# A routed expert layer: rows gathered and put back by 0/1 matrix products instead of through DRAM

## The edit

The scatter, the sorted list in DRAM, the second turn of the rows, the store of each expert's result and the gather are gone. In their place each window selects its own rows and returns its own results by products with matrices of zeros and ones, or of zeros and gate weights:

- A window's slots are numbered from 32 times its number, so `SLOTS` replaces `POS`: every expert starts at a multiple of 32. VectorE compares the slots with the window's 32 numbers (`EQ`, `OH`, 128 tokens by 32 for each of 4 token tiles).
- `gather()`: 16 products of `OH` with `N2R` give the 32 rows, 256 values in each of four column groups. VectorE turns them in 32x32 blocks straight from PSUM and adds the shift (`rows_in`).
- The middle turn on TensorE (L520) becomes a VectorE block transpose; w1 and w3 are read in contiguous stretches and the permutation moves to VectorE's multiply.
- `combine`: `WT` (32 slots by 512 tokens, four copies, one for each 32 partitions) holds the gate weight where a slot is a token's. Eight products, 32 rows by 128 outputs by 512 columns, give all 1024x512 values of this window's contribution, and VectorE adds each to `xT`. Window w puts back the results of window w-1. The first four go to banks 1, 3, 4, 6 right behind the w1/w3 products, the other four to 7, 1, 3, 4 behind the gather.
- Two VectorE instructions over 512 columns and an addition make the next `WT`, and `next_choice` the next `OH`.
- The slot and weight of every token go over DRAM once (four small writes and one read spread to 128 partitions) to become rows; VectorE waits for that before its first window.
- The router takes the group's maximum with reductions over all four token tiles at once instead of `max` and `max_index` per tile, and makes the counts of all tiles in four wide products.
- The angle tables are made between windows 7 and 8 on VectorE, their sines on ScalarE between windows 9 and 10. The five small position loads move from ScalarE's queue to GpSimd's.
- The second block's loads in `ring` no longer wait for the gather.

The diff, cut:

```diff
-TURN_ORDER = (0, 7, 1, 2, 3, 4, 5, 6)
+TURN_ORDER = (0, 2, 4, 6, 1, 3, 5, 7)
+COMBINE_BANKS = (1, 3, 4, 6, 7, 1, 3, 4)
+LAST_BANKS = (0, 7, 1, 3, 4, 5, 6, 2)
...
@@ sp_moe
+            sp.wait_ge(S("slots_turned"), 1)
+            by_block = slots_d.rearrange("c (b i) -> b c i", i=WIN)
+            for b in range(NT):
+                sp.dma_start(by_block[b], PWT[WIN * b:WIN * b + 16, :]).then_inc(S("slots_moved"), 16)
+            sp.wait_ge(S("slots_moved"), 16 * NT)
+            sp.dma_start(TAIL[:, 4096:6144], slots_d.rearrange("c t -> (c t)").rearrange("(o n) -> o n", o=1).to_broadcast([P, 2048])) \
+                .then_inc(S("slots_moved"), 16)
@@ pool_moe
-            for k in range(TOPK):
-                for t in range(NT):
-                    pool.indirect_dma_start(
-                        out=sorted_d, out_offset=bass.IndirectOffsetOnAxis(ap=POS[:, 4 * k + t:4 * k + t + 1], axis=0),
-                        in_=N2R[:, t, :], in_offset=None).then_inc(S("scattered"), 16)
...
-                    pool.dma_start(y_d[window(start, i), :].rearrange("r (t c) -> t r c", c=256), YO).then_inc(S("y_stored"), 16)
...
-                pool.indirect_dma_start(out=YG[:, n, :], out_offset=None, in_=y_d[0:NASG, :],
...
@@ pe_moe
+            def gather():
+                for t in range(NT):
+                    for j in range(4):
+                        m = mm(PS[WIN * j:WIN * j + WIN, 5, 0:256], OH[:, t, :], N2R[:, t, 256 * j:256 * j + 256], t == 0, t == NT - 1)
+                m.then_inc(S("g_mm"), 1)
+
+            def combine(i, bank):
+                k = TURN_ORDER[i]
+                r = slice(WIN * (k // 2), WIN * (k // 2) + WIN)
+                return mm(PS[:, bank, :], YO[r, P * (k % 2):P * (k % 2) + P], WT[r, :], True, True)
...
-                                m = mm(v3(PS[WIN * j:WIN * j + WIN, 0, 0:2 * P], P), XW[b][:, k, :],
-                                       w13[:, :, k, j::4], k == 0, k == KD - 1)
+                                m = mm(v3(PS[WIN * j:WIN * j + WIN, 0, 0:2 * P], P), XW[:, k, :],
+                                       w13[:, :, k, P * j:P * j + P], k == 0, k == KD - 1)
                         m.then_inc(S("h_mm"), 1)
-                        pe.wait_ge(S("ht_ready"), CREDIT + w + 1)
-                        pe.transpose(PS[:, 1, 0:P], HR, ident[:, :]).then_inc(S("ht_turned"), 1)
+                        pe.wait_ge(S("wt_ready"), w + 1)
+                        pe.wait_ge(S("yo_act"), w + 1)
+                        pe.wait_ge(S("evac_b"), CREDIT + w)
+                        for n in range(4):
+                            m = combine(n, COMBINE_BANKS[n])
+                        m.then_inc(S("comb_a"), 1)
+                        pe.wait_ge(S("hts_ready"), w + 1)
...
                         m.then_inc(S("y_part"), 1)
+                        pe.wait_ge(S("oh_ready"), w + 2)
+                        gather()
+                        pe.wait_ge(S("evac_a"), CREDIT + w + 1)
+                        for n in range(4, KD):
+                            m = combine(n, COMBINE_BANKS[n])
+                        m.then_inc(S("comb_b"), 1)
...
@@ act_moe
-            act.dma_start(POSI, a["positions_2"].to_broadcast([P, T])).then_inc(S("pos_landed"), 16)
...
+            def window_step(w):
+                act.wait_ge(S("h_mm"), CREDIT + w + 1)
+                act.activation(HS, PS[:, 0, 0:P], ACT.Silu).then_inc(S("hs_ready"), 1)
+                act.wait_ge(S("comb_b"), w + 1)
+                act.wait_ge(S("y_part"), CREDIT + w + 1)
+                act.activation(YO, PS[:, 2, 0:256], ACT.Copy).then_inc(S("yo_act"), 1)
@@ dve_moe
+            def rows_in(n, step):
+                dve.wait_ge(S("g_mm"), n)
+                dve.transpose(out=XW, in_=PS[:, 5, 0:256].rearrange("p (i k) -> p k i", k=KD)).then_inc(S("window_step"), 1)
+                dve.wait_ge(S("window_step"), step)
+                dve.tensor_tensor(XW, XW, SHIFT[:, :, None].to_broadcast([P, KD, WIN]), ALU.add).then_inc(S("xw_ready"), 1)
+            def add_chunk(i, bank):
+                k = TURN_ORDER[i]
+                return dve.scalar_tensor_tensor(out=xT[:, k, :], in0=PS[:, bank, :], scalar=MOD[:, 40 + k:41 + k],
+                                                in1=xT[:, k, :], op0=ALU.mult, op1=ALU.add)
+            def window_step(w):
+                dve.wait_ge(S("hs_ready"), w + 1)
+                dve.tensor_tensor(HR.rearrange("p (k c) -> p k c", k=4), HS.rearrange("p (c k) -> p k c", k=4),
+                                  PS[:, 0, P:2 * P].rearrange("p (c k) -> p k c", k=4), ALU.mult).then_inc(S("window_step"), 1)
+                dve.wait_ge(S("window_step"), 4 * w + 3)
+                dve.transpose(out=HT, in_=HR).then_inc(S("hts_ready"), 1)
+                dve.wait_ge(S("comb_a"), w + 1)
+                for n in range(4):
+                    m = add_chunk(n, COMBINE_BANKS[n])
+                m.then_inc(S("evac_a"), 1)
+                rows_in(w + 2, 4 * w + 4)
+                dve.wait_ge(S("comb_b"), w + 1)
+                for n in range(4, KD):
+                    m = add_chunk(n, COMBINE_BANKS[n])
+                m.then_inc(S("evac_b"), 1)
+                for k in range(TOPK):
+                    m = dve.scalar_tensor_tensor(out=(WT0, WT)[k], in0=ROWS[:, k, :], scalar=PCW, in1=ROWS[:, TOPK + k, :],
+                                                 op0=ALU.is_equal, op1=ALU.mult)
...
+                dve.tensor_tensor(WT, WT, WT0, ALU.add).then_inc(S("wt_ready"), 1)
+                next_choice(w + 2, 4 * w + 6)
...
+            dve.wait_ge(S("slots_moved"), 16 * NT + 16)
+            with dve.Fori(0, TABLES_DVE) as w:
+                window_step(w)
             dve_tables(dve)
...
+            with dve.Fori(TABLES_DVE, total) as w:
+                window_step(w)
```

More of the change, by code:

```diff
@@ L361, in table, with window_count @@
             return eng.value_load(TAB[0:1, bass.ds(NEXP * row + e, 1)], min_val=lo, max_val=hi)
-        def window(start, i):
-            return bass.ds(nc.s_assert_within(start + WIN * i, 0, NASG, skip_runtime_bounds_check_because="its rows are its expert's"), WIN)
-        ROW_START, ROW_NWIN, ROW_BEFORE, ROW_END = range(4)
+        ROW_NWIN, ROW_BEFORE, ROW_END = range(3)
         MAXW = NEXP + NASG // WIN
+        TABLES_DVE, TABLES_ACT = 8, 10
+        def window_count(eng):
+            return table(eng, ROW_END, NEXP - 1, NEXP, MAXW)
         def sp_moe(sp):
@@ L481, in pe_moe @@
[L481 to L497 removed]
+            place(PS[:, 5, 0:4 * NEXP], above[:, :], CNT, True)
@@ new lines, in pe_moe @@
+            for s_ in range(NT - 1):
+                n = NT - 1 - s_
+                place(v3(PS[:, 5, NEXP * (s_ + 1):4 * NEXP], NEXP), ones[:, :], CNT[:, s_, None, :].to_broadcast([P, n, NEXP]), False)
+            pe.wait_ge(S("vector_milestone"), AFTER["windows_ready"] + 1)
+            nw = NWC[0:NEXP, 0:1].to_broadcast([NEXP, P])
+            place(v3(PS[:, 5, 0:4 * NEXP], NEXP), nw, above[0:NEXP, None, 0:NEXP].to_broadcast([NEXP, NT, NEXP]), False, True) \
+                .then_inc(S("router_product"), 1)
@@ L539, in pe_moe @@
+            pe.wait_ge(S("yo_act"), total + 1)
+            pe.wait_ge(S("n2_rows"), 8)
+            for n in range(KD):
+                combine(n, LAST_BANKS[n]).then_inc(S("comb_last"), 1)
             pe_second(pe, mm, stats)
         def act_moe(act, squares_done, root):
-            act.wait_ge(S("rstd_used"), 3)
-            act.dma_start(POSI, a["positions_2"].to_broadcast([P, T])).then_inc(S("pos_landed"), 16)
-            for j in range(4):
-                act.dma_start(PCOL[32 * j:32 * j + 32, :], a["inv_freq"].rearrange("(f o) -> f o", o=1)) \
-                    .then_inc(S("pos_landed"), 16)
@@ L698, in dve_moe @@
-            total = table(dve, ROW_END, NEXP - 1, 1, MAXW)
-            dve.wait_ge(S("y_part"), CREDIT + total)
-            dve.wait_ge(S("y_stored"), 16 * total + 16)
-            dve.memset(SPARE[:, 2:3], 0.0).then_inc(S("vector_milestone"), 1)
-            for t in range(NT):
-                dve.wait_ge(S(f"gathered{t}"), 16 * TOPK)
-                link(dve.tensor_scalar(YG[:, t, :], YG[:, t, :], WTS[:, 0, t:t + 1], None, ALU.mult))
-                dve.scalar_tensor_tensor(out=YG[:, t, :], in0=YG[:, NT + t, :], scalar=WTS[:, 1, t:t + 1],
-                                         in1=YG[:, t, :], op0=ALU.mult, op1=ALU.add).then_inc(S("moe_rows"), 1)
+            dve.transpose(out=PWT, in_=PW).then_inc(S("slots_turned"), 1)
@@ L902, in sp_second @@
                             sp.wait_ge(S("y_part"), CREDIT + last_ring)
-                        elif L == 0:
-                            for t in range(NT):
-                                sp.wait_ge(S(f"gathered{t}"), 16 * TOPK)
                     i = SLAB2 + j
```

254 lines of the change are left out of this document (96 added, 158 removed).

## What the kernel has to compute

```
gp = softmax(xt @ w_grp + b_grp);  g_p, g_idx = top_k(gp, 1)          # 8 groups
el = (xt @ w_er + b_er).reshape(t, 8, 8)[own group]                   # 8 experts of that group
ep = softmax(el);  e_p, e_loc = top_k(ep, 2);  e_p = e_p / sum(e_p)
weights = g_p * e_p;  e_glob = g_idx * 8 + e_loc                      # 2 experts of 64 per token
for every (token, expert):  y = (silu(x @ w1[e]) * (x @ w3[e])) @ w2[e]     # w1, w3: 1024x512, w2: 512x1024
moe[token] += weight * y
h = h + g2 * moe
```

## Baseline

| | us |
|---|---|
| median of 3 runs (3091.29 to 3113.51) | 3098.37 |
| span of the profiled execution | 3092.5 |
| start of the first expert product | 925.3 |
| first expert load that the loop itself issues | 943.8 |
| landing of the last expert's w1 and w3 | 1881.1 |
| first addition to `xT` after the loop | 1916.8 |

### Profiler output for the unedited kernel

One profiled execution on the slowest core, in us unless ns is written; L12 is line 12 of the kernel. 1 busy time (PEld: TensorE's weight loads), 2 busy tenths in 40 slices (PEclk: granted clock), 3 DMA queues, 4 the chain that ended last, 5 costly groups with the idle time before them and its releaser, 6 DMA issues.

```text
span 3092.5 us, 42087 instructions
## 1 busy us (share of the span) xinstructions
PE 2606.2 (84%) x15133; PEld 1583.0 (51%) x15134; DVE 1268.4 (41%) x2259; ACT 720.8 (23%) x1358; POOL 697.2 (23%) x707
## 2 busy tenths in 40 slices
PE   7998999999957666666666665999989999998998
PEld 3445444777842222222222222667558877655687
DVE  3557599437550000000000003772474548245544
ACT  3118012003131111111111111222453113144420
POOL 1006011225420000000000002321065461203642
PEclk9999999999979988888888887999999999999999
DMA  8346222133347999999999997132002223200030
GB/s 235 112 156 241 82 82 82 55 137 136 140 169 330 424 424 425 425 425 425 425 424 424 424 425 295 56 124 82 1 2 82 82 84 124 82 28 1 10 128 28
DMA packets 131093, 605.49 MB, mean 196 GB/s; under 512 B 16436, under 2 KB 35476, under 8 KB 105380
## 3 DMA queue, kind: packets, MB, share of 16 engines
q1 hardware_dynamic: 115872, 581.58, 47.3%
q0 software_dynamic: 12192, 17.53, 2.3%
q10 hardware_dynamic: 2916, 4.85, 0.4%
HBM read 588.73 MB, written 15.11 MB: 195 GB/s over the span
## 4 chain that ended last, share of the span: by engine, by line
PE 64%; DMA 24%; DVE 8%; issue 1%; ACT 1%; SPq 1%; POOL 0%; DVEq 0%; ACTq 0%; POOLq 0%
PE PS L2200 31%; PE PS L1946 23%; DMA S<-in_w 22%; PE PS L1009 7%; PE PS L1257 1%; DMA ring<-in_w_ada 1%; DVE TAIL L1685 1%; DVE RSTD L1641 1%; DVE TAIL L752 1%; SPq L376 0%; DVE S L1728 0%; DVE tri L2798 0%; DVE PS L1824 0%; PE PS L496 0%; DMA ring<-decay_rows 0%
## 5 line engine op out<-in xcount | busy, mean ns | idle before, releaser
L2200 PE MATMUL PS<-nT,ring 128*128 128x512 f32 x1248 | 548.5, 597 | 7.3 <-ACT nT L2573 2.7
L2200 PE MATMUL PS<-ring,S 128*32 128x256 f32 (+3 forms) x3400 | 337.6, 540 | 166.6 <-DMA ring<-in_w 136.3
L2200 PE MATMUL PS<-S 128*32 128x256 f32 (+3 forms) x3328 | 357.6, 548 | 137.9 <-DMA S<-in_w 117.2
L2200 PEld LDWEIGHTS PS<-nT,ring 128*128 128x128 f32 x1248 | 235.2, 191 | 293.2 <-issue 281.8
L2200 PEld LDWEIGHTS PS<-ring,S 128*32 128x32 f32 (+1 forms) x3400 | 143.5, 128 | 339.1 <-issue 312.7
L694 DVE TENSOR_TENSOR S<-S,PS 128x128 f32<-128x128 f32 x65 | 18.7, 288 | 710.4 <-ACT S L586 710.4
L2200 PEld LDWEIGHTS PS<-S 128*32 128x32 f32 (+1 forms) x3328 | 134.9, 133 | 312.1 <-issue 265.5
L435 POOL DMA_DIRECT2D expert_rows<-S x65 | 44.9, 690 | 948.9 <-ACT S L589 873.8
L2914 DVE SCALAR_TENSOR_TENSOR S<-S,COL 128x512 f32<-128x512 f32 x240 | 171.0, 785 | 0.0
L1946 PE MATMUL PS<-S 128*128 128x256 f32 x712 | 165.1, 379 | 0.0
L1946 PE MATMUL PS<-S,ring 128*128 128x256 f32 x696 | 164.6, 381 | 0.5 <-ACT PAIR L1993 0.5
(11 more groups left out here) (471 smaller groups left out, 3804.1 us busy)
## 6 DMA issues: line engine op xcount, KB each, us to landing
ring<-in_w SPq DMA_DIRECT2D x96, 2048.0 KB, 21.8
S<-in_w SPq DMA_DIRECT2D x96, 2048.0 KB, 21.8
ring<-in_w_in SPq DMA_DIRECT2D x40, 2048.0 KB, 7.8
ring<-in_w_ada SPq DMA_DIRECT2D x12, 2048.0 KB, 10.1
TAIL<-decay_rows SPq DMA_DIRECT2D x20, 640.0 KB, 5.4
expert_rows<-S POOLq DMA_DIRECT2D x65, 128.0 KB, 10.4
ring<-in_w_ssm_out SPq DMA_DIRECT2D x4, 2048.0 KB, 8.2
ring<-in_cmp_w SPq DMA_DIRECT2D x4, 2048.0 KB, 8.3
```

The costliest lines, as they stand in the source:

```text
L2200: return pe.matmul(o, l, r, start=start, stop=stop)
```

## Measured

The kernel now needs 2.8% less time.

The changed kernel takes **3013.16 us** (median of 4 runs, 3006.10 to 3014.99) against 3098.34 us for the kernel before on the same chip. The ratio is 0.9716, 95% interval 0.9695 to 0.9737. I had forecast 3026, range 3008 to 3070. Two more sets of runs of the same kernel gave 3014.37 (ratio 0.9718, interval 0.9684 to 0.9751) and 3013.80 (0.9719, 0.9696 to 0.9742).

The account below looks back on a forecast made before the run. The prediction took the expert loop to be bound by its DMA weight stream. Head -36, stream -20 and tail -16 sum to -72, span 3092.5 to 3020.5; with 5.9 added, 3026 us, range 3008 to 3070.

Parts of the forecast that it names:

- The bound: Expert loop: the DMA stream of expert weights sets the pace, full at 424 to 425 GB/s, with TensorE early by 12.7 us.
- Term 1, the head, -36: Before the expert loop: first expert products at 888.3 instead of 925.3, `h_mm` of expert 0 at 908 instead of 943.8; -36 us.
- Term 2, the stream, -20: Expert loop's loads: without result stores, at an unchanged total of 424.4 GB/s, an expert takes 14.82 instead of 15.14; -20 us.
- The window's prices: One window's steps: w1/w3 products 3.9, combine group 1.2, w2 products and gather 1.9 each; fits under 14.8 us.
- Block transposes at the low ends: VectorE in a window: not in the trace, priced at 0.29 and 0.42 us as copies, against 0.84 and 1.7.
- The ring of 12: VectorE's chain of steps and waits through one window, the ring that limits: 12 us, below the stream's 14.8.
- The tables between windows 7 and 8: Angle tables on VectorE, 9.9 us, covered by the lead of earlier windows; without it they would cost up to 7.
- Term 3, the tail, -16: After the last load lands: first final addition at +19.2 us instead of +35.7, store, gather and weighing gone; -16 us.
- The offset: Whole kernel: the median was 5.9 us above the profiled span, added to the predicted span of 3020.5.
- The slower rival: Loop: TensorE becomes the bound, serial combine products with w1/w3 products at 7.5, 18.3 us per window, 3265 us; chance 0.08.
- my second rival: Loop: the window chain sets the pace, combine products serial at 3.5 each, 15.2 us per window, 3066 us; chance 0.13.
- The decision point: Loop: 15.7 us per window, above which the change loses.

Follow-up runs that it names:

- two store kernels: Changed kernel with one 128 KB store per window put back, as 1 KB pieces or in another cut meant as 512 B pieces: 3039.76 us and 3036.43 us.
- e_stride: Changed kernel with w1 and w3 read at every fourth element again: 3023.46 us, ratio 0.9761.
- e_serial: Changed kernel with all eight combine products of a window taken from one row group instead of four: 3264.38 us, ratio 1.0524.
- e_two_groups: Changed kernel with the combine products taken from two row groups in turn instead of four: 3017.86 us, ratio 0.9740.
- the kernel with both edits: Changed kernel with w1/w3 read at every fourth element and all combine products in one row group: 3348.32 us, ratio 1.0800.

## Review

### Why the prediction was right, and where its terms were off

**The bound.** Right. The chain of waits before said that the stream sets the loop, and it still does: VectorE's busy time rose from 1268.4 us to 1832.4, TensorE's from 2606.2 to 2683.2, and the loop changed by what the DMA queues carried.

**Term 1, the head, -36: measured -40.1.** The order of events was as told: counts at 879.4, the first multiply held by the slot rows, with TensorE's path only half a microsecond earlier, where I had 3. Counted from the reciprocal, the first expert products came 1.3 us later than I had them (19.0 instead of 17.7; half of it is the gather, 3.64 where I took 3). What I mis-sized is the way of the slot rows: I gave them 10.7 us from the turned positions (885.3) to the landed read (896), and it took 7.3 (887.87 to 895.16), since the four small writes, 3.93 in my sum as a store's, needed 1.3 to issue and 1.41 more to land, and the spread read took 4.56 for my 5.4 and more. That is -3.4. The other -0.9 is the stretch from the first multiply to the loop's first load, 9.6 where I had 10.5.

**Term 2, the stream, -20: measured -27.7.** This is the largest miss. I had three values: 0, -20 by bytes at a constant total rate, and -24 by the stores' share of engine time. I took the constant rate because 425 GB/s stood in every full slice. It was not constant: 424 with the stores, 428 without. The two store kernels split the term: 18.5 us are the bytes, as the term said, and about 10 go with some 93 more small packets per store (that they are the cause is inferred, above); the earlier trace rows already showed them among its 9214 packets under 512 B. Share of engine time (2.6%) was the nearer of the two measures, and still short of the 3.0% that the stream gained.

**The window's prices.** w1/w3 products 3.9: 3.66, by contiguity, as e_stride shows. Combine group 1.2: 1.14, by row groups, as e_serial and e_two_groups show. The Trainium skill's factor (TensorE: Matmul & The Clock Gate, "Part 3: Packing small matmuls — row/col tiling") is 3.07 for four such products; here it is 3.2. Block transposes at the low ends: 0.31 and 0.45. The ring of 12: 11.3. The tables between windows 7 and 8: covered, as said.

**Term 3, the tail, -16: measured -17.35.** 19.2 forecast, 18.35 found. The w1/w3 products behind the last load were 5.25 for my 5.5, and the last `WT` was ready 16.1 us behind the wait, for my 17.7. From there to the first final addition it took 2.2 for my 1.5: I had priced the last combine products at full clock, and they ran at 0.50.

**The offset.** I had carried the 5.9 us by which the median before stood above its profiled span over to the new kernel. There it is 2.5 (3013.16 against 3010.7). That makes 3.4 of the 13 us between forecast and result, and it is no property of the change.

**The slower rival was priced wrongly, and this matters more than the misses.** I held that the change loses only if two things fail together, serial combine products and slow w1/w3 products, at 18.3 us per window; serial products alone were my second rival at 15.2 us and 3066, still faster than before. Measured, serial products alone give 3264 and even half of them 3138. Two steps of that price failed. The first is the wait it was summed over. I took TensorE's work in a window; the chain of waits of these kernels is a ring in which both combine groups, the w2 products and the gather stand on TensorE, and then 4.9 us of VectorE's additions and masks follow before the next `WT` is ready. At full clock TensorE's part is 10.9 us with serial groups (1410.11 to 1421.03 in the kernel with both edits), so this ring is 15.8 us, an estimate: 0.6 above my 15.2, and at the decision point by itself. The second, and the larger, is the sum of durations at one clock: it took 1.93 us for the w2 products and the gather whatever stood before them, and the fallen clock makes the other 2.4 us of the 18.2 measured. The decision point itself (15.7 us per window) held: 14.68 is faster, 16.64 slower. So one condition was between the forecast and a slower kernel, not two, and 0.08 was too small a chance unless were trusted fully.

### What to carry to other kernels

When a loop is bound by its weight stream, look first at what else rides in that stream: a result store of 2.1% of the bytes cost 3.0% of the time here, and a high count of packets under 512 B in the DMA view went with the dearer form of the store. Work taken off such a loop's engines gives nothing inside it, but sets how early the stream starts and how long the last item takes behind it. And when you replace a DMA by small products on TensorE, spread them over the row groups of the array: in one group they took three times as long, and what followed them mostly ran at half the clock. With two groups it did so in some windows, with four only behind a long wait.

### What the runs showed of the hardware that was not expected

- The granted clock can fall while TensorE is busy without a gap, behind products of 32 rows in one row group. In the kernel with one such group per window the clock was 0.79 within the group and 0.50 behind it, and the w2 products, which take 1.93 us at full clock, took 3.64. Behind two row groups in turn they took 2.9 to 3.5 us in 17 of the first 22 windows and never later in the loop; behind four, once in 64 windows, after a wait of 6.8 us.
- Falls after idle time (5.48 instead of 3.66 us for the w1/w3 products) are there in the changed kernel and cost it 1.6 us behind the last load and about 1 us in the last combine products (2.17 instead of 1.14 to the first addition).
- Products that read every fourth fp32 value took 7.5 us at either clock level; contiguous ones took 3.66 at full clock and 5.48 at a mean granted clock of 0.65.
- Two stores of the same 128 KB, differently cut, cost the stream 28.5 and 18.5 us over 65 windows, with 109 and 16 packets under 512 B in each.
- A loop count read from memory by VectorE's sequencer between a landed load and the first instruction took 1.1 us (895.16 to 896.29).
